# Two gated blocks, retention and sparse attention: the shared SBUF region starts 384 bytes later

## What was changed

One tensor of 96 float32 elements per partition, 384 bytes, is allocated ahead of the shared region. Nothing reads or writes it. Every tile allocated after it begins 384 bytes later, so that the region begins at 128 modulo 2048. The instructions, their order and their waits are the same.

```diff
         rstok = sb("rstok", [128, 4])
         rso = sb("rso", [128, 16])
         sums = sb("sums", [128, 4])
+        sb("origin", [128, 96])
         BANK = [ctx.enter_context(nc.psum_tensor(f"bank{i}", [128, 512], F32)) for i in range(8)]
 
         with ExitStack() as ar:
```

## The computation

```python
h = rms_norm(x, norm2)
gate, up = jnp.split(h @ w_ffn_in, 2, axis=-1)      # 1024 -> 2 x 2816
x = x + (jax.nn.silu(gate) * up) @ w_ffn_out        # 2816 -> 1024
```

## Baseline

| what | value |
|---|---|
| median of 3 runs (lowest to highest) | 2249.03 us (2246.31 to 2250.26) |
| the profiled execution | 2248.05 us, span 2246.3 us |
| TensorE matmul busy | 2160.4 us, 96% |
| TensorE weight load busy | 1775.9 us, 79% |
| VectorE busy | 1043.5 us, 46% |
| ScalarE busy | 855.4 us, 38% |
| the chain that ended last | TensorE 88%, VectorE 6%, ScalarE 4% |
| matmuls of the tile helper (L377) in that chain | 69% of the span |

### Profiler output for the unedited kernel

How to read it: one execution, slowest core, us unless ns; L and a number is a source line. 1 busy time by engine, 2 the same in 40 slices (tenths; PEclk the granted TensorE clock), 3 DMA queues, 4 the chain that set the end, 5 groups by cost and what they waited for, 6 DMA issues and landing times.

```text
span 2246.3 us, 26323 instructions
## 1 busy us (share of the span) xinstructions
PE 2160.4 (96%) x10268; PEld 1775.9 (79%) x10268; DVE 1043.5 (46%) x1934; ACT 855.4 (38%) x1466; POOL 12.7 (1%) x24
## 2 busy tenths in 40 slices
PE   7799999999999999999999999999999999999997
PEld 6577788888777787787888888777888977888886
DVE  5536444433354355334544432565666736444323
ACT  4564333322233323333333322344766844333221
POOL 0000000000000000000000000000000000000000
PEclk9899999999999999999999999999989999999998
DMA  3212323333322232232233233322001022333331
GB/s 129 67 65 75 94 95 102 94 92 93 103 67 76 75 97 69 65 103 66 94 96 102 92 96 94 136 94 85 29 13 36 2 80 70 95 94 102 89 94 63
DMA packets 51818, 184.44 MB, mean 82 GB/s; under 512 B 5818, under 2 KB 6090, under 8 KB 51440
## 3 DMA queue, kind: packets, MB, share of 16 engines
q1 hardware_dynamic: 49248, 171.99, 24.6%
q0 software_dynamic: 2160, 10.63, 1.4%
q10 hardware_dynamic: 288, 0.15, 0.0%
HBM read 180.61 MB, written 2.14 MB: 81 GB/s over the span
## 4 chain that ended last, share of the span: by engine, by line
PE 88%; DVE 6%; ACT 4%; issue 2%; DMA 0%; SPq 0%; DVEq 0%; ACTq 0%
PE bank L377 69%; PE bank L425 6%; PE bank L763 3%; PE bank L743 2%; PE bank L646 1%; DVE WL L1227 1%; PE bank L734 1%; PE bank L757 1%; PE bank L733 1%; PE bank L464 1%; ACT WH L808 1%; PE bank L636 1%; PE bank L442 1%; DMA RAW<-in_w_in_t 0%; ACT AH L818 0%
## 5 line engine op out<-in xcount | busy, mean ns | idle before, releaser
L377 PE MATMUL bank<-AH,WH 128*128 128x512 f32 x1648 | 653.1, 401 | 24.9 <-ACT AH L818 17.8
L1227 DVE TENSOR_TENSOR WL<-RAW,WH 128x1024 fp32r<-128x1024 f32 (+1 forms) x326 | 391.4, 1205 | 606.4 <-ACT WH L808 605.4
L377 PE MATMUL bank<-AL,WH 128*128 128x512 f32 x1648 | 644.4, 395 | 3.1 <-DVE AL L1245 3.1
L377 PE MATMUL bank<-AH,WL 128*128 128x512 f32 x1648 | 640.9, 394 | 2.4 <-DVE WL L1227 2.4
L808 ACT ACTIVATE WH<-RAW 128x1024 fp32r<-128x1024 f32 (+1 forms) x326 | 338.1, 1042 | 597.4 <-PE bank L377 509.9
L377 PEld LDWEIGHTS bank<-AH,WH 128*128 128x128 f32 x1648 | 313.4, 190 | 96.3 <-issue 22.7
L377 PEld LDWEIGHTS bank<-AL,WH 128*128 128x128 f32 x1648 | 313.1, 190 | 71.8 <-DVE AL L1245 9.8
L377 PEld LDWEIGHTS bank<-AH,WL 128*128 128x128 f32 x1648 | 313.6, 190 | 69.2 <-DVE WL L1227 3.7
L377 PE MATMUL bank<-HH,WL 128*128 128x512 f32 x528 | 208.6, 395 | 0.0
L377 PE MATMUL bank<-HH,WH 128*128 128x512 f32 x528 | 208.6, 395 | 0.0
L377 PE MATMUL bank<-HLO,WH 128*128 128x512 f32 x528 | 208.5, 395 | 0.0
(11 more groups left out here) (261 smaller groups left out, 2310.7 us busy)
## 6 DMA issues: line engine op xcount, KB each, us to landing
RAW<-in_ffn_in SPq DMA_DIRECT2D x132, 512.0 KB, 3.5
RAW<-in_ffn_out SPq DMA_DIRECT2D x48, 512.0 KB, 3.5
RAW<-in_ret_t SPq DMA_DIRECT2D x32, 512.0 KB, 3.5
RAW<-in_ffn_out SPq DMA_DIRECT2D x24, 384.0 KB, 3.1
RAW<-in_w_in_t SPq DMA_DIRECT2D x17, 512.0 KB, 3.7
RAW<-in_ret_v SPq DMA_DIRECT2D x16, 512.0 KB, 3.9
RAW<-in_ret_out SPq DMA_DIRECT2D x16, 512.0 KB, 3.6
RAW<-in_nsa_t SPq DMA_DIRECT2D x9, 512.0 KB, 3.5
```

The costliest lines, as they stand in the source:

```text
L377: t = e.matmul(BANK[b][:, :], wt[:, sl], xx[:, kk, :], start=kk == 0 and n == 0, stop=kk == kt - 1 and n == 2)
L1227: e.tensor_tensor(WL[w][:, 0:n], RAW[r][:, 0:n], WH[w][:, 0:n], ALU.subtract).then_inc(w_low.did(v))
```

## Measured

The edit hardly moved the run time (-0.41%).

| | before | after |
|---|---|---|
| median of ten runs (lowest to highest) | 2248.49 us (2245.44 to 2250.53) | 2237.72 us (2234.59 to 2243.55) |
| span of the profiled execution, mean granted TensorE clock (share of the full one) | 2246.3 us, 0.975 | 2241.8 us, 0.970 |

The ratio is 0.9959, 95% interval 0.9947 to 0.9971: 0.4% faster. The ten executions after differ in TensorE's mean granted clock: four with 0.970 or 0.971, the profiled one among them, took 2241.31 to 2243.55 us, six with 0.973 or 0.974 took 2234.59 to 2237.92 us.

The account below looks back on a forecast made before the run. The prediction took TensorE, 96% busy over most of the span with back-to-back 512-column matmuls, as the bound. Its likeliest sum was nought, as 2160 matmuls keep 233.3 ns: 2249 us, from 2235 to 2263.

Parts of the forecast that it names:

- the likeliest case: On the whole kernel: 2160 matmuls keep their 233.3 ns, so no change, 2249 us; within 0.2% had chance 0.52.
- the lower end: The quick end of the predicted range for the whole kernel, 2235 us, from 2234.6 us if all 14.4 us went.
- a rival: Cost depends on where the split falls in region rows: 14.4 us could go, 2234.6 us; faster by over 0.2%, chance 0.23.
- the step that the likeliest case rested on: For the region's rows: straddling two 2048-byte blocks causes the 6.7 ns, at 128 as at 1792, so nothing is gained.
- That TensorE's pace differed by the address of the moving row: In back-to-back TensorE stretches: 226.7 ns a matmul with AH or AL, 233.3 ns with HH and HLO.
- That AH begins at 0 modulo 2048: On the moving operands AH and AL: they begin at 0 modulo 2048, so AH's 2048-byte rows lie in one block.
- That straddling a 2048-byte boundary is the cause: Region rows straddle two 2048-byte blocks at 1792 and at 128, so the 6.7 ns a matmul stay.
- That all 14.4 us could go if the place of the split mattered: On 2160 matmuls: 6.7 ns each could go, giving 2234.6 us; faster by over 0.2% had chance 0.23.
- That nothing would change in attention: On VectorE and ScalarE operations on the region, hidden behind TensorE outside the attention stage: nothing expected there.
- That 128 might be a worse start, 2263 us: On the region's matmuls: the new start doubles the 6.7 ns, 2263.4 us; slower by over 0.2% had chance 0.25.

## Looking back

### Why the prediction was right in its range and wrong in its reason

The measured 2237.72 us lie in the range of 2235 to 2263 us, but the likeliest case, no change at 2249 us with a chance of 0.52, did not come; the kernel was 0.4% faster, which had 0.23. That the time lies in the range is luck as far as the reason goes: the lower end was the price of a rival, and the step that the likeliest case rested on failed.

In what follows the region is the part of SBUF that the change shifts, with the tiles HH, HLO, RH, RL, MH and ML; AH and AL are activations that lie ahead of it, and WH and WL the weights. The moving operand is the one whose 512 columns a matmul streams past its weights.

- **That TensorE's pace differed by the address of the moving row: right.** The trace before has 226.7 ns from start to start with AH or AL as the moving operand and 233.3 ns with the region's tiles, back to back at the full clock. That 6.7 ns on 2160 matmuls (14.4 us) was what could move was right as well: after the change all 2160 run at about 226.7 ns, and the stages that use them are 14.1 us shorter.
- **That AH begins at 0 modulo 2048: wrong.** It was taken from the sizes of the tiles alone. The program's first tile begins at byte 16512, so AH and the weights begin at 128 modulo 2048.
- **That straddling a 2048-byte boundary is the cause, so that the cost stays when the region goes to 128: this step failed.** AH's rows straddle one too and are quick, and rows of the region put at 0, where they straddle none, ran at 233.3 ns. What sets the pace is where the moving row begins against where the weights begin, modulo 256 bytes. Before the change the region stood 1664 bytes from the weights modulo 2048, which is 128 modulo 256; the change brings it to 0. This is the main cause of the faster kernel, shown by moving the weights instead: with the weights and the slots that they are loaded to at 1792, the region's own start, and nothing else at another residue, the region's matmuls went to 226.7 ns and AH's to 233.3 ns, and the kernel took 2270.89 us, 25.4 us more than the kernel before beside it. With AH, the weights and the region all at 1792 every such matmul was quick.
- **That all 14.4 us could go if the place of the split mattered: the size held, by another cause.** The median shows 10.8 us (2248.49 - 2237.72) of it. In the profiled execution attention took 256.1 us instead of 248.5 and the stage of retention before its output product 353.7 instead of 350.4, with the same instructions and TensorE's granted clock at 0.91 and 0.97 instead of 0.95 and 0.98. Among the ten executions after, those with a mean clock of 0.970 or 0.971 took 2242.7 us on average and those with 0.973 or 0.974 took 2236.6 us; the three executions of the kernel before whose clock is on record had 0.975 to 0.977. In the profiled execution the clock thus took back most of the gain; how much it took from the median is not shown, as one execution of each kernel was profiled.
- **That nothing would change in attention: not so in the profiled execution.** New addresses of its tiles are not needed for the longer stage: with the weights alone moved, and the region's tiles for attention where they were in the kernel before, it took 256.0 us at a clock of 0.91 too; and with pads only ahead of the products' tiles it took 248.1 us at 0.94 in two kernels. In the same way the stage of retention took 353.9 us with AH and the weights at 1792, where retention's own tiles had not moved. That the mean clock varies from one execution of a kernel to the next is shown by the ten of the changed kernel; what decides it in an execution stays open.
- **That 128 might be a worse start, 2263 us: did not come.** No start that was tried made the three matmuls of a block of weights slower than 233.3 ns on average: distances of the row's start from the weights' start of 32 and of 128 modulo 256 gave 233.3 ns, 64 gave 228.9 ns, 0 and 256 gave 226.7 ns.

### What to carry to other kernels

Where a kernel is bound by back-to-back matmuls, read the start-to-start time of the same matmul for each tile that it streams; here a difference between tiles of one shape was a matter of where they lay. Begin the moving tiles and the weight slots at the same residue modulo 256 bytes, all kinds of weights alike: here 384 idle bytes were worth 14 us of TensorE's time. Only 128 x 512 matmuls of four-byte elements with a weight load between any two were tried. Take the residues from the addresses that the program really gives, with what is reserved ahead of the first tile, and not from the sizes of the tiles.

### What the runs showed of the hardware that was not expected

A 128 x 512 matmul of four-byte elements, with a 128 x 128 weight load between any two, ran at 226.7 ns from start to start with row and weights at the same residue modulo 256 bytes, and at 233.3 ns with 128 bytes between them. The slow pace is not even: in the kernel before the intervals alternate, 229 and 238 ns, with whichever operand comes. With WL alone 128 bytes apart the matmul before WL's and WL's own took 232.3 and 234.0 ns.

Over the three matmuls of a block of weights the loss came in steps of 6.7 ns, one third of what a slow block loses. From the start of a block to the start of the next it took about 680 ns with all at one residue, 700 ns with the row 32 or 128 bytes from all weights, 693 ns with the row 128 bytes from WL alone, and 687 ns with one row of the two 128 bytes apart, whichever it was, or with both 64 bytes apart. Why it comes in such steps stays open.

The Trainium skill, "SBUF — State Buffer", section "Who interferes with whom", gives TensorE two read ports, one for the moving operand and one for the weight load, and calls them independent. In this case the two operands aren't free of each other in time: moving only the weights' addresses changed the pace of rows that had not moved, by 6.7 ns of 226.7 ns, and the measurement decides. Whether they meet at the ports or elsewhere is not shown.
